# One layer with two attention branches and 32 experts: the last up matrix in pieces, attention scores in 64-row halves, and queries without a norm

### Which function is being tuned?

```python
def l2_norm(x):
    return x * lax.rsqrt(jnp.sum(x * x, axis=-1, keepdims=True) + EPS)
...
def masked_probs(s, mask):
    s = jnp.where(mask, s.astype(jnp.float32), NEG)
    m = jnp.max(s, axis=-1, keepdims=True)
    p = jnp.where(mask, jnp.exp(s - m), 0.0)
    return p / jnp.maximum(jnp.sum(p, axis=-1, keepdims=True), 1e-30)
...
# second branch: q, k, v from silu(conv(.)), heads of D = 128
    q = l2_norm(q) * (D ** -0.5)
    k = l2_norm(k)
...
    o = chunk_gated_delta(q, k, v, g, beta).transpose(0, 2, 1, 3)      # linear in q
    o = rms_norm(o, out_norm_g) * jax.nn.silu(u_z.astype(jnp.float32).reshape(B, T, H, D))
...
def expert_ffn(xb, wg, bg, wu, bu, wd, bd):
    gate = jnp.minimum(xb @ wg + bg, SWIGLU_LIMIT)
    up = jnp.clip(xb @ wu + bu, -SWIGLU_LIMIT, SWIGLU_LIMIT)
    glu = gate * jax.nn.sigmoid(gate * SWIGLU_ALPHA)
    return ((up + 1.0) * glu) @ wd + bd
```

### What was edited?

The second half of the last expert's up matrix is loaded as four pieces with a signal each (the down matrix had that already), nothing is gathered behind the last expert, and its activation is computed, turned and copied in two halves. The scores of an attention step are four matmuls with 64 rows of keys and queries each, in place of two with 128 rows of block-diagonal keys; mask and maximum are one VectorE operation for each head. The queries of the second branch are neither scaled nor turned: their squared sums come from eight one-column matmuls and go into the epsilon of the output norm.

```diff
 # SyncE, end of the weight stream
-            halves(0, TURNS - 1, CHUNKS * (BODY + 1) - 6, CHUNKS * (BODY + 1) - 1)
-            last_chunk()
+            halves(0, TURNS - 1, CHUNKS * (BODY + 1) - 6, CHUNKS * (BODY + 1) - 3)
+            last_half(1, "up", 3)
+            halves(0, TURNS - 1, CHUNKS * (BODY + 1) - 2, CHUNKS * (BODY + 1) - 1)
+            last_half(2, "down", 1)
 # TensorE, front
-            def turn_qk(k):
...
+            def q_squares():
+
+                pe.wait_ge(sem("qsq_ready"), 1)
+                o = take(("qss",))
+                for t in range(T2):
+                    for hd in range(4):
+                        m = pe.matmul(o[:, 4 * t + hd:4 * t + hd + 1], qsq[:, hd, t * P:(t + 1) * P], ones[:, 0:1],
+                                      start=True, stop=True)
+                done(m, ("qss",))
...
                 elif i == 5:
-                    turn_qk(1)
+                    turn_k()
                     products("kk", 4)
-                    turn_nat(0)
+                    q_squares()
...
                 elif i == 7:
-                    turn_qk(0)
                     products("qk", 0)
...
+                n = P * (t + 1)
+                o = [take(("s", t, b, g, q)) for q in range(2)]
                 for k in range(2):
-                    o = take(("s", t, b, g, k))
-                    n = P * (t + 1)
-                    m = pe.matmul(o[:, 0:2 * n], qT[:, 2 * g + k, t * P:(t + 1) * P], kbd[:, b, g, :, 0:n],
-                                  start=True, stop=True)
-                    done(m, ("s", t, b, g, k))
+                    for q in range(2):
+                        m = pe.matmul(o[q][:, k * n:(k + 1) * n], qT[64 * q:64 * q + 64, 2 * g + k, t * P:(t + 1) * P],
+                                      kT2[64 * q:64 * q + 64, b, g, 0:n], start=True, stop=True)
+                        if k == 1:
+                            done(m, ("s", t, b, g, q))
 # TensorE, experts (final: the last expert)
...
                         if apart:
-                            pe.wait_ge(sem(f"piece_landed{c}"), 16)
+                            pe.wait_ge(sem(f"{apart}_piece_landed{c}"), 16)
+                        if blocks and j == j0 and c % 2 == 0:
+                            pe.wait_ge(sem("aT_read"), blocks + c // 2)
...
-                    gather(1 - par, m + 1)
+                    if not final:
+                        gather(1 - par, m + 1)
...
+                    if final:
+
+                        for k in range(2):
+                            pe.wait_ge(sem("act_ready"), n + 1 + k)
+                            for j in (2 * k, 2 * k + 1):
+                                i = pe.transpose((bT2, bT1)[k][:, j * P:(j + 1) * P], m_act[:, j * P:(j + 1) * P], ident)
+                            i.then_inc(sem("act_turned"), 1)
 # ScalarE
...
-                    ev_qk(1)
-                    ev_nat(0)
+                    ev_k()
...
-                    ev_qk(0)
...
                     silu(0)
+
+                    act.wait_ge(sem("silu_ready"), 4)
+                    act_(qsq, qkT[:, 0:4, :], ACT.Square).then_inc(sem("qsq_ready"), 1)
...
-                elif i == 5:
-                    root(ssq[:, :, 0:4], "ssq_ready", "sqq_ready", 2)
...
+                    if last and par == 1:
+                        for k in range(2):
+                            act.wait_ge(sem("act_turned"), n + 1 + k)
+                            copy(m_aT[:, 256 * k:256 * k + 256], (bT2, bT1)[k][:, 256 * k:256 * k + 256]).then_inc(sem("aT_read"), 1)
 # VectorE
...
+            def q_eps():
+
+
+                o = full(dve, ("qss",))
+                link_read(V.tensor_scalar(ssq[:, :, 0:4], o[:, 0:8].rearrange("p (t n) -> p t n", t=T2),
+                                          EPS * HD, EPS * EPS * HD, ALU.mult, ALU.add), ("qss",))
...
-                for k in range(2):
-                    o = full(dve, ("s", t, b, g, k))
-                    link_read(V.scalar_tensor_tensor(out=p_[:, 2 * k:2 * k + 2, 0:n],
-                                                     in0=o[:, 0:2 * n].rearrange("p (q s) -> p q s", q=2),
-                                                     scalar=DH ** -0.5, in1=bcast(mask.unsqueeze(1), [P, 2, n]),
-                                                     op0=ALU.mult, op1=ALU.add), ("s", t, b, g, k))
-                link(V.tensor_reduce(mx[i % 2], p_[:, :, 0:n], AX.X, ALU.max))
+
+                for q in range(2):
+                    o = full(dve, ("s", t, b, g, q))
+                    for k in range(2):
+                        ins = V.tensor_tensor_reduce(out=p_[:, 2 * k + q, 0:n], in0=o[:, k * n:(k + 1) * n], in1=mask,
+                                                     scale=DH ** -0.5, scalar=-PAD, op0=ALU.add, op1=ALU.max,
+                                                     accum_out=mx[i % 2][:, 2 * k + q:2 * k + q + 1])
+                    link_read(ins, ("s", t, b, g, q))
...
-                elif i == 5:
-                    l2_squares(0)
                 elif i == 6:
 
-                    l2_scale(0)
...
-                rstd(sso[:, t, :], HD, "sso_ready", "sqo_ready")
+                link_as(V.scalar_tensor_tensor(out=sso[:, t, :], in0=sso[:, t, :], scalar=1.0 / HD, in1=ssq[:, t, 0:4],
+                                               op0=ALU.mult, op1=ALU.add), "sso_ready")
...
+                    for k in range(2 if final else 1):
+
+                        cs = slice(2 * k, 2 * k + 2) if final else slice(0, 4)
...
+                        V.tensor_scalar(m_uc.rearrange("p (q c) -> p q c", c=4)[:, :, cs],
+                                        bU[:, :].rearrange("p (q c) -> p q c", c=4)[:, :, cs], -7.0, 7.0, ALU.max, ALU.min)\
+                            .then_inc(sem("up_read"), 1)
```

More of the change, by code:

```diff
@@ L143, in pe_front_order @@
         elif i == 7:
-            j += [("xT", 0, 0), ("xT", 1, 0), ("qk", 0), ("qk", 1), ("nat", 0, 2), ("nat", 1, 2), ("T0", 0), ("T0", 1)]
+            j += [("qk", 0), ("qk", 1), ("nat", 0, 2), ("nat", 1, 2), ("T0", 0), ("T0", 1)]
         if (b, g) == (0, 0):
             j += [("OT", t)]
-        j += [("s", t, b, g, k) for k in range(2)]
+        j += [("s", t, b, g, q) for q in range(2)]
         if i > 0:
@@ L418, in used, with left_out @@
             eng.wait_ge(freed[s], uses + 1)
+        def left_out(r):
+            return 0 if isinstance(r, int) else 1
         def bcast(ap, shape):
@@ L534, in chunks, with last_half @@
                     sp.dma_start(pairv(s), whole[j % 6 // 2][turn * (2 * BODY) + j // 6]).then_inc(landed[s], 16)
-            def last_chunk():
-                s, uses, _ = chunk(0, TURNS - 1, CHUNKS * (BODY + 1) - 1)
+            def last_half(w, name, back):
+                s, uses, _ = chunk(0, TURNS - 1, CHUNKS * (BODY + 1) - back)
                 sp.wait_ge(freed[s], uses)
                 for c in range(4):
-                    sp.dma_start(ringv(s)[:, 1024 * c:1024 * c + 1024], wexp[2][NE - 1, 1][:, 1024 * c:1024 * c + 1024])\
-                        .then_inc(sem(f"piece_landed{c}"), 16)
+                    sp.dma_start(ringv(s)[:, 1024 * c:1024 * c + 1024], wexp[w][NE - 1, 1][:, 1024 * c:1024 * c + 1024])\
+                        .then_inc(sem(f"{name}_piece_landed{c}"), 16)
             halves(0, 0, 0, SINGLY)
@@ L1024, in turn_rows, with stream @@
                 i.then_inc(sem("rows_turned"), 1)
-            def stream(o, r, turn, j0, lhs, opens=False, pieces=False):
+            def stream(o, r, turn, j0, lhs, opens=False, pieces=False, blocks=None):
                 for j in (j0, j0 + 1):
                     s, _, val = chunk(r, turn, j)
-                    apart = pieces and j == CHUNKS * (BODY + 1) - 1
+                    apart = pieces and {CHUNKS * (BODY + 1) - 3: "up", CHUNKS * (BODY + 1) - 1: "down"}.get(j)
                     if j == j0:
@@ L1053, in pair @@
                     n = it * 2 + par
-                    m = n + r
+                    m = n + r - left_out(r)
+                    final = last and par == 1
                     if not (head and par == 0):
@@ L1059, in pair @@
                     for w, o in enumerate((bG, bU)):
-                        stream(o, r, turn, j0 + 6 * par + 2 * w, m_hT[par], pieces=(last and par == 1))
-                    gather(1 - par, m + 1)
+                        stream(o, r, turn, j0 + 6 * par + 2 * w, m_hT[par], pieces=final)
+                    if not final:
+                        gather(1 - par, m + 1)
                     if par == 0:
@@ L1069, in pair @@
                         i.then_inc(sem("selw_turned"), 1)
[L1070 to L1077, removed]
+                    if final:
[4 more added lines that the diff above has]
+                            i.then_inc(sem("act_turned"), 1)
+                    else:
+                        pe.wait_ge(sem("act_ready"), n + 1 + left_out(r))
+                        for j in range(4):
```

(35 more changed lines are left out.)

81 lines of the change are left out of this document (43 added, 38 removed).

### What did one profiled run look like?

How to read it: one execution, slowest core, us unless ns; L and a number is a source line. 1 busy time by engine, 2 the same in 40 slices (tenths; PEclk the granted TensorE clock), 3 DMA queues, 4 the chain that set the end, 5 groups by cost and what they waited for, 6 DMA issues and landing times.

```text
span 1146.7 us, 12560 instructions
## 1 busy us (share of the span) xinstructions
PE 1090.6 (95%) x5163; PEld 452.5 (39%) x5163; DVE 343.2 (30%) x693; ACT 198.0 (17%) x389; POOL 34.4 (3%) x45
## 2 busy tenths in 40 slices
PE   8999999999999999999899999989899999999996
PEld 5577587543333333333233333333333333333332
DVE  2477745322231313222222231313122213222222
ACT  4246754310000000101010100000001000101000
POOL 1001240000000000000000000000000000000000
PEclk9999999999999999999999999999999999999999
DMA  9824234799999999999999999999999999999994
GB/s 318 273 74 128 93 148 167 299 417 429 433 428 433 429 430 432 433 426 434 430 430 432 429 435 428 432 432 429 432 432 432 430 432 432 430 430 430 433 423 162
DMA packets 34791, 429.87 MB, mean 375 GB/s; under 512 B 6380, under 2 KB 11980, under 8 KB 20652
## 3 DMA queue, kind: packets, MB, share of 16 engines
q1 hardware_dynamic: 34732, 429.02, 89.3%
HBM read 427.96 MB, written 1.05 MB: 374 GB/s over the span
## 4 chain that ended last, share of the span: by engine, by line
PE 70%; DMA 22%; DVE 3%; ACT 3%; issue 1%; SPq 0%; POOL 0%; DVEq 0%; ACTq 0%; POOLq 0%
PE bank L1043 44%; DMA ring<-in_exp_w_up_dram 14%; DMA nsa<-in_exp_w_up_dram 7%; PE bank L629 4%; PE bank L616 4%; PE bank L1084 3%; PE bank L646 3%; PE bank L887 2%; ACT nsa L1128 2%; PE bank L982 2%; PE bank L1014 2%; DVE nsa L1896 1%; PE bank L637 1%; PE bank L1072 1%; DVE nsa L1892 1%
## 5 line engine op out<-in xcount | busy, mean ns | idle before, releaser
L1043 PE MATMUL bank<-ring,nsa 128*64 128x512 f32 x2464 | 543.3, 595 | 17.4 <-DMA ring<-in_exp_w_up_dram 9.2
L1043 PEld LDWEIGHTS bank<-ring,nsa 128*64 128x64 f32 x2464 | 174.8, 137 | 367.0 <-issue 343.2
L1128 ACT ACTIVATE nsa<-bank 128x512 f32<-128x512 f32 (+7 forms) x153 | 77.9, 528 | 511.3 <-PE bank L1014 250.3
L1043 PE MATMUL bank<-nsa 128*64 128x512 f32 x608 | 136.3, 601 | 4.5 <-DMA nsa<-in_exp_w_up_dram 3.1
L1886 DVE TENSOR_SCALAR nsa<-bank 128x512 f32<-128x512 f32 x32 | 22.1, 691 | 227.2 <-PE bank L1043 227.2
L1902 DVE COPY nsa<-bank 64x512 f32<-64x512 f32 x32 | 22.2, 694 | 213.1 <-PE bank L1043 213.1
L1125 ACT ACTIVATE nsa<-nsa 128x512 f32<-128x512 f32 (+3 forms) x36 | 21.3, 594 | 339.8 <-DVE nsa L1886 339.7
L1043 PEld LDWEIGHTS bank<-nsa 128*64 128x64 f32 x608 | 42.8, 138 | 92.7 <-issue 84.7
L1892 DVE TENSOR_SCALAR nsa<-bank 128x512 f32<-128x512 f32 x32 | 22.1, 691 | 168.9 <-PE bank L1043 168.9
L1084 PE MATMUL bank<-nsa 128*128 128x512 f32 x128 | 59.5, 604 | 12.5 <-ACT nsa L1128 12.5
L1014 PE MATMUL bank<-rA,nsa 128*64 128x512 f32 x264 | 62.3, 592 | 0.1
(11 more groups left out here) (215 smaller groups left out, 631.5 us busy)
## 6 DMA issues: line engine op xcount, KB each, us to landing
ring<-in_exp_w_gate_dram SPq DMA_DIRECT2D x22, 4096.0 KB, 35.5
ring<-in_exp_w_up_dram SPq DMA_DIRECT2D x22, 4096.0 KB, 37.6
ring<-in_exp_w_down_dram SPq DMA_DIRECT2D x21, 4096.0 KB, 35.0
nsa<-in_exp_w_down_dram SPq DMA_DIRECT2D x6, 4096.0 KB, 34.9
nsa<-in_exp_w_up_dram SPq DMA_DIRECT2D x5, 4096.0 KB, 33.6
nsa<-in_exp_w_gate_dram SPq DMA_DIRECT2D x5, 4096.0 KB, 37.8
ring<-in_exp_w_down_dram SPq DMA_DIRECT2D x9, 2048.0 KB, 12.7
ring<-in_exp_w_gate_dram SPq DMA_DIRECT2D x8, 2048.0 KB, 11.9
```

Of the source, the lines that this page charges most:

```text
L1043: i = pe.matmul(o[64 * fh:64 * fh + 64, :], lt, wc, start=(opens and cc == 0), stop=(cc == 7), skip_group_check=True)
L1128: return nc.scalar.activation(o, i, ACT.Copy)
```

### How long did it take before?

| quantity | before |
|---|---|
| time, median of 3 runs | 1149.26 us (1148.83 to 1150.24) |
| time of the profiled execution | 1148.68 us |
| its span | 1146.7 us |
| TensorE busy | 1090.6 us, 95% of the span |
| VectorE, ScalarE busy | 343.2 us, 198.0 us |
| HBM read | 427.96 MB, 374 GB/s over the span |

### What was expected?

The weight stream was taken to set the pace: its start, its length and what follows its last bytes. Front 4.7 us plus tail 3.3 us gave 8 us: 1141.3 us, range 1137.8 to 1145.8.

### Did it help?

The kernel now needs 0.53% less time.

| | before | after |
|---|---|---|
| time, median of 5 runs, side by side | 1148.84 us (1148.34 to 1150.24) | 1143.92 us (1142.48 to 1144.71) |
| ratio, 95% interval | | 0.9947 [0.9937, 0.9958] |
| time and span of the profiled execution | 1148.68, 1146.7 us | 1144.71, 1142.8 us |
| first score matmul to first expert matmul | 59.80 to 232.48: 172.68 us | 61.09 to 230.34: 169.25 us |
| from there to TensorE's last long wait for weights | to 1061.82: 829.34 us | to 1060.17: 829.83 us |

The change gains 4.9 us. In these two profiles 3.4 us come from the front, 1.7 from the tail, and the stream of weights between them is 0.5 us longer than before.

A forecast was written before the change was run, and what follows sets the result against it.

The forecast's parts named there:

- 4.7 from the front: First score to first expert matmul: about 4.5 us from scores, queries near zero, VectorE 0.5 at most; passed to the stream.
- a shorter front passes to the end: Weight stream, about 430 GB/s from slice 8 on: its start is tied to the front, so the front's 4.7 us reach the end.
- the scores would return 4.5 us: Front, eight attention steps, 10.3 us of score matmuls: row groups overlap, so 64-row scores cost little over half, returning about 4.5 us.
- the queries' change is near zero: Front: 16 dropped transposes return 1.75 us, but eight one-column matmuls replace them, four such taking 0.79 us; near zero.
- VectorE's relief is worth 0.5 us at most: Front: VectorE loses some 7 us of work, which hides TensorE's short waits; 0.5 us at most.
- the tail would return 3.3 us: Last expert: 0.9 us of matmul after the up landing, halved activation about 2; down ends at 1132 instead of 1135.4.
- The bound that the forecast set by the last bytes: End of the down matmuls: last 4.2 MB need 9.8 us after 1121.3, plus a piece's 0.9, giving 1132.
- The strongest way to the other side: Row groups writing full-height outputs don't overlap; added weight loads and smaller transfers eat the tail: 1148.5 us; slower 0.03, within 0.2% 0.08.

### Why was the prediction right in its direction and its sums too large?

The forecast was 1141.3 us, a gain of 8 us: 4.7 from the front (from the first score matmul to the first expert matmul) and 3.3 from the tail (from TensorE's last long wait for weights, near 1060 us, to the last addition to the output). Measured were 1143.92 us, a gain of 4.9, and 4.3 in a second pairing of the two kernels (1145.40 beside 1149.68 us); the profiles give 3.4 from the front and 0.7 to 1.7 from the tail. So the time lies in the forecast's range of 1137.8 to 1145.8 us, but neither sum came out. That the front still returned 3.4 us is in part luck: 1.2 us of it came from the queries, which the forecast had put near zero.

**The main cause of the gain is that two groups of 64 rows of TensorE work on the scores at the same time.** The matmuls of the two groups start in pairs 7 ns apart, a pair every 112 ns, where 128-row matmuls with block-diagonal keys on as many columns started 215 to 219 ns apart. With the 128-row scores put back in the changed kernel, the time from the first score to the first expert matmul rises from 169.2 to 171.49 us, and the kernel takes 1147.85 us, with VectorE's mask and maximum fused or not. The changed kernel and its variants with 128-row scores were not run side by side, but each beside the kernel before; by the ratios to it (0.9982 and 0.9980 with 128-row scores, 0.9947, 0.9958 and 0.9964 with 64-row scores) it is 2 to 4 us of time, the largest part of the gain.

**That a shorter front passes to the end: right.** TensorE's last long wait for weights ended 829.34 us after the first expert matmul before, and 829.83 us in the changed kernel, in other variants 829.09 to 829.80 (830.68 in one, whose clock had fallen a wait earlier), at 430 GB/s throughout. In the profiles, what the front gains arrives there within half a microsecond, and behind that wait TensorE's own work sets the end of the changed kernel.

**That the scores would return 4.5 us: the mechanism was right, the size was not.** The forecast took a block of scores to cost little over half of what it had cost. The eight blocks became 3.5 us shorter, and the front only 2.3. Half of the old block would be 0.43 and 0.86 us; measured were 0.65 and 1.06, in each 0.2 us more, whatever the width. The turns right behind a block take 0.58 us for 0.44, and TensorE now waits 0.19 us for VectorE once, where it had just had no need to. I had priced the overlap from the bias matmuls, eight of 512 columns on two groups of rows and two of columns, where a fixed cost for each block hardly shows; part of it is visible in the starts, of which the first two pairs are 214 ns apart and not 112. The Trainium skill ("TensorEngine Tiling (Array Packing)", Key Properties) says that TensorE drains when the tiling mode changes. The fixed 0.2 us and the longer neighbours agree with that; no run here measures the drain by itself.

**That the queries' change is near zero: right for the matmuls, wrong for the front.** The one-column matmuls take 1.68 us where the turns took 1.75 by the chain of waits. But with the queries changed alone the front went from 172.68 to 171.49 us. TensorE's idle time in it fell by 0.6 us, for three short waits for VectorE, ScalarE and GpSimd went; the other 0.6 us are in TensorE's own time, half of it with the turns. In time it is 0.7 us, with an interval that includes no gain at all (ratio 0.9992 [0.9983, 1.0001]).

**That VectorE's relief is worth 0.5 us at most: right.** For the mask and the maximum it is nothing. With 128-row scores the kernel took 1147.85 us with the old mask and maximum and 1147.85 with the fused ones, with the same front to 0.01 us, although the fused form saves 3.6 us of VectorE's work. What VectorE no longer does for the queries took one wait of 0.21 us with it. (The forecast also put all 17.4 us of the expert matmuls' idle time to transfers; 10.5 us of it ended with one and 6.8 with ScalarE. Its sum doesn't rest on that.)

**That the tail would return 3.3 us: wrong, it was 0.7 to 1.7.** This is the step that failed most. The forecast saw the last half of the up matrix land at 1121.30 us and 3.68 us of matmul behind it, and took all but 0.9 us of that as movable. But TensorE had been busy with the first half of the same matrix until 1120.7 us; it had waited 0.61 us. Matmuls whose data come earlier, on an engine that is already busy, don't end earlier; only such waits could go. The last 64 matmuls of the gate and up matrices took 14.8 us with that wait and 13.91 without: 0.9 us, where the forecast had 2.8. In the changed kernel the last piece of the up matrix landed at 1119.37 us, about 0.5 us after TensorE came to that half, so no more than that was there to wait for. The bound that the forecast set by the last bytes was right but did not bind: the down matrix was complete at 1131.09 us before and at 1129.24 after, there about 1 us before TensorE came to its last quarter. From the up matrix to the down matrix 2.62 us passed with the activation in halves, where the forecast had about 2 and the old way took 3.28: 0.7 us. From the last long wait to the last addition the kernel took 78.01 us before and 76.28 after, 1.7 less; but 77.00 in the changed kernel with the last expert's changes undone, whose TensorE came too late to wait for the landing, only 0.7 more. In time the last expert's changes alone gave 1.7 us (ratio 0.9985 [0.9975, 0.9996]), and undoing them alone cost 1.0 (1146.41 for 1145.40 us, not clear of the noise).

**The strongest way to the other side**, that row groups which write full-height outputs don't overlap, did not happen: issued one group after the other in the program, their matmuls still started in pairs, 13 ns apart, and the kernel took 1144.37 us. No run here has 64-row scores whose groups don't overlap.

What stays open: the scores alone, put into the kernel before, gave no gain in the median (1149.27 us, ratio 0.9999 [0.9987, 1.0011]), although its profile, of 1146.50 us, has the front 2.5 us shorter and the last addition 1.7 us earlier. By their medians the three parts alone add up to less than the whole (ratios 0.9985, 0.9999 and 0.9992, against 0.9947 to 0.9964). Two things that vary were seen in profiles: the clock that falls behind the last long wait (1.69 us, in this variant's profile too), and a long branch behind the last addition (7.55 us, in one profile of another variant). Either may have hidden the gain, but that it did is not shown; so the 2.3 us are shown in the front, and their full arrival in the kernel's time only with the other changes in place.

### What carries over to other kernels?

Before a landing is counted as the start of the work behind it, look at the row of the engine that waited: what can be gained is the idle time in that row (0.61 us here), not the work behind it (3.68 us). Block-diagonal matmuls, half of whose entries are zeros, can be cut into row groups that run at once, but each cut block had a fixed price, 0.2 us here and some more at the neighbours, so cutting blocks of 0.86 us brought a quarter, and blocks of 1.72 us brought two fifths. Runs of one kernel here lay up to 7.6 us apart, so compare where the last useful instruction ends, too, and not the medians alone.

### What did the runs show of the hardware that was not expected?

At the turn of the expert loop TensorE stands idle, for nothing that the profile shows, and how long depends on the program. TensorE's timeline there, before, after, and the changed kernel again:

```profile
565.15 1.74 PE L982 MATMUL bank<-btab,nsa 32*64 32x512 f32 x8 [3.12 <-issue]
```

```profile
569.98 1.98 PE L1001 MATMUL bank<-btab,nsa 32*64 32x512 f32 x8 [10.09 <-issue]
```

```profile
567.19 1.98 PE L1001 MATMUL bank<-btab,nsa 32*64 32x512 f32 x8 [8.67 <-issue]
```

It is 2.70 to 3.94 us in the six kernels that lack the 64-row scores or the queries' change, and 8.54 to 10.09 us in the four profiles that have both, so it goes with the program and not with chance. A branch record of 6.1 to 7.3 us lies there in each of the ten profiles. It is not the whole of it: in the changed kernel the branch ends at 563.61 us, TensorE starts 6.4 us later, and between them is next to no record. The Trainium skill ("Runtime: NRT & Kernel Launch", Instruction fetch mechanics) says that a taken branch to a target outside the fetched window waits until the code has been fetched; the long branches here and at the end agree, but no record here shows the fetch itself. The longer idle time did not reach the end: from the first expert matmul to the last long wait for weights the kernel before and the changed kernel's second profile, with 5.5 us more of it, both took 829.34 us. TensorE waits less for the weights instead.

The granted clock fell to about half (1.2 of 2.4 GHz) for a few us behind idle time of only 2.05 us at the first score, in every profile but that with the last expert changed alone, and behind a wait of 2.5 us near 1060 us in five of ten, where it cost 1.69 us (1.44 in one). TensorE's timeline there, in two profiles:

```profile
1061.81 8.78 PE L1051 MATMUL bank<-ring,nsa 128*64 128x512 f32 x32 [2.54 <-DMA ring<-in_exp_w_up_dram]
```

```profile
1060.17 7.09 PE L1064 MATMUL bank<-ring,nsa 128*64 128x512 f32 x32 [2.52 <-DMA ring<-in_exp_w_up_dram]
```

The first is of the last expert changed alone, with granted clocks of 0.88 and 0.70 from 1060 to 1068 us; the second of the changed kernel, with 1.00, behind the same wait. None of the four profiles with 64-row scores and the queries' change lost it there (one had lost it a wait earlier, at 1050 us, and then waited only 0.83 us); whether that is chance is open. In the changed kernel's profile it also fell from 12 to 16 us (0.64), and the first score came 1.3 us late, at 61.09; in the same kernel's other profile it did not fall there, and the first score started at 59.79. In all three profiles with this fall the first score came at 61.09 us or later, in the seven others by 60.52.
